# A mixture-of-experts layer on one core: the order of the weight loads from the second pair of experts on

## What was changed

The constant that sets how many of the last pairs have the down loads of t + 1 ahead of the gate-up loads of t + 2 goes from 3 to 14. The first loop then covers pair 0 alone (it covered pairs 0 to 11), and the second covers pairs 1 to 13 (it covered 12 and 13). The code behind the loops, for pair 14, isn't touched; nor are the bytes, the sizes, the buffers or what each load waits for.

```diff
-IN_ORDER = 3
+IN_ORDER = 14
```

## The computation

```python
def reference(x, ...):
    mix = hybrid_mixer(x, ...)
    x = layer_norm(ALPHA * x + mix, ln1_g, ln1_b)
    ffn = moe_ffn(x, ...)
    return layer_norm(ALPHA * x + ffn, ln2_g, ln2_b)

# moe_ffn, for each of the 32 experts e, on the tokens routed to it (xb):
gu = xb @ w_gu[e] + b_gu[e]                       # w_gu[e]: 1024 x 2048
gate = jnp.minimum(gu[:, :1024], 7.0)
up = jnp.clip(gu[:, 1024:], -7.0, 7.0)
act = gate * jax.nn.sigmoid(1.702 * gate) * (up + 1.0)
y = act @ w_dn[e] + b_dn[e]                       # w_dn[e]: 1024 x 1024
out = out.at[tok].add(y * weight)                 # top-4 softmax weight
```

## The kernel as it stood

| | before |
|---|---|
| time, median of 3 | 1120.94 us |
| profiled execution: its own time, its span | 1122.3 us, 1120.2 us |
| granted TensorE clock, mean | 0.991 |
| TensorE matmul busy | 1056.4 us (94%) |
| VectorE, ScalarE busy | 236.9 us (21%), 152.1 us (14%) |
| weight queue (q1) | 425.34 MB, 91.8% of the 16 DMA engines |
| HBM traffic over the span | 380 GB/s |
| chain that ended last, by engine | PE 62%, DMA 31% |

### Profiler output for the unedited kernel

The page is one execution under the profiler, slowest core; times in us unless marked ns, Lnnn a source line. Parts: engine busy times, 40 slices in busy tenths (PEclk is TensorE's granted clock), DMA queues, the critical chain, the costliest instruction groups (busy, mean ns, idle before and its releaser), DMA issues.

```text
span 1120.2 us, 14786 instructions
## 1 busy us (share of the span) xinstructions
PE 1056.4 (94%) x5449; PEld 454.1 (41%) x5450; DVE 236.9 (21%) x727; ACT 152.1 (14%) x318; POOL 20.6 (2%) x50
## 2 busy tenths in 40 slices
PE   8999999989999999999999989999999999999995
PEld 7778644333434342323232233434343334343331
DVE  2454663102111111111101201111111111111023
ACT  2144511010101010101000010101010101011020
POOL 2001110000000000000000000000000000000000
PEclk9999999999999999999999989999999999999998
DMA  9823569779999999999999999999999999999995
GB/s 314 315 85 70 192 282 407 335 318 419 427 426 427 425 427 427 425 427 426 427 426 426 425 396 430 426 426 429 424 428 425 428 423 427 425 424 427 430 389 188
DMA packets 49508, 426.33 MB, mean 381 GB/s; under 512 B 5145, under 2 KB 9034, under 8 KB 16714
## 3 DMA queue, kind: packets, MB, share of 16 engines
q1 hardware_dynamic: 48544, 425.34, 91.8%
q10 hardware_dynamic: 938, 0.64, 0.2%
HBM read 424.91 MB, written 1.05 MB: 380 GB/s over the span
## 4 chain that ended last, share of the span: by engine, by line
PE 62%; DMA 31%; DVE 3%; ACT 1%; issue 1%; ACTq 1%; SPq 0%; DVEq 0%
PE PB L826 60%; DMA WB<-in_w_down_dram 27%; DMA WB<-in_w_gate_up_dram 3%; PE PB L1221 1%; DVE S L1735 1%; DVE S L1739 1%; ACT S L748 0%; ACT WB L800 0%; DVE S L1602 0%; ACTq L572 0%; DVE S L1854 0%; DVE S L1636 0%; PE PB L935 0%; DVE K L1845 0%; DVE X L1641 0%
## 5 line engine op out<-in xcount | busy, mean ns | idle before, releaser
L826 PE MATMUL PB<-WB,S 128*64 128x512 f32 (+5 forms) x3328 | 726.3, 587 | 30.7 <-DMA WB<-in_w_down_dram 25.3
L826 PEld LDWEIGHTS PB<-WB,S 128*64 128x64 f32 (+2 forms) x3328 | 246.1, 139 | 498.8 <-issue 432.7
L826 PE MATMUL PB<-S 32*64 32x512 f32 (+7 forms) x594 | 135.6, 603 | 3.3 <-ACT S L744 1.4
L1735 DVE TENSOR_SCALAR S<-PB 128x512 f32<-128x512 f32 (+1 forms) x34 | 23.5, 691 | 472.3 <-PE PB L826 472.3
L748 ACT ACTIVATE S<-S 128x512 f32<-128x512 f32 x32 | 20.2, 630 | 481.1 <-DVE S L1735 481.1
L1777 DVE COPY S<-PB 64x512 f32<-64x512 f32 x30 | 20.5, 683 | 283.5 <-PE PB L826 283.5
L826 PEld LDWEIGHTS PB<-S 32*64 32x64 f32 (+5 forms) x594 | 38.3, 144 | 73.6 <-issue 66.7
L826 PEld LDWEIGHTS PB<-S,X 128*128 128x128 f32 x512 | 59.7, 192 | 12.5 <-issue 12.1
L826 PE MATMUL PB<-S,X 128*128 128x128 f32 x512 | 63.9, 278 | 0.1
L826 PE MATMUL PB<-S,WB 128*128 128x256 f32 (+1 forms) x320 | 58.2, 382 | 0.5 <-ACT S L582 0.5
L826 PEld LDWEIGHTS PB<-S,WB 128*128 128x128 f32 (+1 forms) x320 | 44.7, 169 | 11.5 <-issue 2.2
(11 more groups left out here) (212 smaller groups left out, 335.7 us busy)
## 6 DMA issues: line engine op xcount, KB each, us to landing
WB<-in_w_gate_up_dram SPq DMA_DIRECT2D x128, 2048.0 KB, 25.6
WB<-in_w_down_dram SPq DMA_DIRECT2D x112, 1024.0 KB, 21.7
S<-in_w_down_dram SPq DMA_DIRECT2D x16, 1024.0 KB, 28.7
WB<-in_w_in_dram SPq DMA_DIRECT2D x3, 2048.0 KB, 15.6
WB<-in_w_in_dram SPq DMA_DIRECT2D x1, 2144.0 KB, 15.3
WB<-in_w_in_dram SPq DMA_DIRECT2D x2, 1024.0 KB, 11.2
WB<-in_w_out_dram SPq DMA_DIRECT2D x2, 1024.0 KB, 10.3
WB<-in_w_out_dram SPq DMA_DIRECT2D x1, 2048.0 KB, 8.0
```

Source lines behind the costliest of these rows:

```text
L826: return mm_(o, l, r, start=start, stop=stop, skip_group_check=True)
L1735: ts(g, gate, LIMIT, None, ALU.min).then_inc(s[g_ok], 1)
```

## On the chip

Change in run time: +2.1%.

| | before | after |
|---|---|---|
| time, median of 3 | 1120.94 us | 1143.70 us (1143.57 to 1145.07) |
| ratio | | 1.0211, 95% interval 1.0198 to 1.0225 |
| profiled execution: time, span | 1122.3, 1120.2 us | 1143.57, 1141.4 us |
| TensorE matmul busy | 1056.4 us | 1057.7 us |
| weight queue (q1) | 425.34 MB, 91.8% | 425.34 MB, 90.1% |

What follows compares the result with a forecast made beforehand. From about 270 us on the weight stream was taken as the bound, at 427 GB/s. The sum was 1120.9 + 16.2 (first block) + 3.5 (second) = 1140.6 us; predicted 1140.5, range 1135 to 1144.5.

Steps and rivals of the forecast that it cites:

- A full weight stream gains nothing by another order: From about 270 us on, with DMA full at 427 GB/s, load order gains nothing; only the queue running dry counts.
- first gap: Behind the extra block in pair 0, no issue until down(2)'s release at 275.31 us: 16 us empty queue, adding 16.2.
- second gap: Behind the second extra block, until new data: 5.4 us dry where before lost 1.9, adding 3.5 us.
- The strongest way to the other side: TensorE releases early enough at both blocks, the queue stays fed, the second's 1.9 us dry vanishes: 1119 us.

## Review

### Why the cause was right and the sum too small

Experts are counted by t, from 0; gate-up(t) and down(t) are TensorE's two stages on expert t. Two experts, 1 and 15, have an extra block, and behind each the forecast saw a gap in the weight stream. Its sum was 1140.6 us (1140.5 was forecast, range 1135 to 1144.5), slower by 19.7 us. Measured were 1143.70 us by the median, slower by 22.8, and a ratio of 1.0211, which on the 1120.94 us of before makes 1144.6. That is at and just beyond the upper end of the range, 1144.5.

**A full weight stream gains nothing by another order: this held.** Between the gaps DMA moved 424 to 430 GB/s in every slice of both kernels. TensorE now waits for gate-up chunks (48.2 us) in place of down chunks (25.3 us). The 22.9 us more aren't a second cause: matmul work is the same (1056.4 and 1057.7 us), so what the stream loses in the gaps comes back later as TensorE's waits. The order by itself costs nothing while the stream is full: with the first four pairs of experts in the old order and ten pairs (4 to 13) in the new, the kernel took only 6.6 us more than before, and all of it is one gap in the stream.

**The main cause.** The program of SyncE issues the loads strictly in turn. With the down loads of t + 1 ahead, the gate-up loads of t + 2 wait for down(t), although their own buffers have been free since gate-up(t). Where TensorE is late, above all behind an extra block, everything queued has been fetched before the next release, and the DMA engines stand empty: 16.3 us in 260 to 280 us, where no load was issued from 251.78 to 274.11, and 8.7 us in 650 to 680 us, where before lost 2.0. This sums to 23.0 us, against 22.8 measured. With the new order only from pair 4 on, the first gap vanished and the cost was 6.6 us. With it only from pair 8 on, right behind the second block, a gap of 16.2 us stood there, and the cost was 16.1 us: fewer changed pairs and a larger loss, so it isn't a cost of each pair. With the tokens beyond 64 of an expert left out, so that there are no extra blocks, the change cost 5.2 us.

**The first gap was sized rightly, its cause only in part.** Forecast were 16.2 us, from the end of the last queued data at 261 us to 2 us behind the next release at 275.31. Measured were 16.3: the data ended near 259.7 and the release came at 274.11, both over 1 us earlier. The forecast laid this gap wholly to the extra block of expert 1. Without extra blocks, 6.0 us of it stay, since at the start of the expert stage TensorE is still behind the stream without any block.

**The second gap was put too small: this is the step that failed.** It was put at 5.4 us, less 1.9 of before, so 3.5 more. It was 8.7 less 2.0, so 6.7 more, and the 3.2 us are nearly all of the miss in the sum. The forecast took 32 us of queued stream from the landing of the last gate-up chunk of expert 15, and against it 3.4 us of matmuls on that chunk, 32 us from there to the release and 2 us to the data. After's rows show both sides off. In 1 us stretches around the gap:

```profile
659.00:660.00 1.00, 1.00 (x11) 1.00 (x11) 0.00 (x0) 0.00 (x0) 0.00 (x0) 1.00 0.91 377
660.00:661.00 1.00, 1.00 (x11) 1.00 (x11) 0.00 (x0) 0.63 (x2) 0.00 (x0) 1.00 0.22 90
...
666.00:667.00 1.00, 1.00 (x8) 0.42 (x6) 0.00 (x0) 0.00 (x0) 0.00 (x0) 1.00 0.00 0
667.00:668.00 1.00, 1.00 (x8) 0.30 (x6) 0.00 (x0) 0.00 (x0) 0.00 (x0) 1.00 0.67 123
668.00:669.00 1.00, 1.00 (x6) 0.29 (x4) 0.00 (x0) 0.00 (x0) 0.00 (x0) 1.00 0.95 295
```

and the timelines of TensorE, VectorE and SyncE:

```profile
629.44 3.65 PE L826 MATMUL PB<-WB,S 128*64 128x512 f32 x16 [1.24 <-DMA WB<-in_w_gate_up_dram]
633.03 1.09 PE L826 MATMUL PB<-S 32*64 32x512 f32 x8
...
634.18 0.69 DVE L1735 TENSOR_SCALAR S<-PB 128x512 f32<-128x512 f32 x1 [14.56 <-PE PB L826]
```

```profile
666.45 3.76 SPq L364 DMA_DIRECT2D WB<-in_w_down_dram  x3
```

TensorE began the last chunk at 629.44 and the stream ended at 660.2, 30.8 us later and not 32: the stream had gone on to later loads for some 1.2 us when the matmuls on the chunk began. From 629.44 to the eviction (VectorE's first instruction on the result) at 634.18 are 4.7 us and not 3.4: the matmuls took 3.65 us, and the bias matmuls (1.09 us) come behind them. To the release at 666.45 they are 37.0 us where 35.4 were reckoned. With 1.2 and 1.6 us more, 5.4 becomes 8.2. Most of the 0.5 us up to 8.7 lies behind the release: the first bytes came about 0.9 us after it, near 667.3, and the slow rise cost some 1.5 us of stream, 2.4 us together where the forecast had 2.

That the 1.2 us is the time from a load's last byte to the semaphore is argued, not shown. The Trainium skill ("DMA: Bandwidth & Descriptors", section "Anatomy of one DMA — SWDGE (gpsimd) path") lays most of a DMA's fixed cost of about 2.0 us to the confirmation that the last byte has landed, for transfers issued by GpSimd. These loads are SyncE's, and no run here measures that confirmation; 1.2 us would be within it.

TensorE's clock isn't behind the miss. Within the second block's work it fell to the lower of its levels, 1.2 GHz, for some 7 us in both kernels: the granted clock was 0.91 and 0.75 in 640 to 650 and 650 to 660 us of after, and 0.78 and 0.88 there before. From the eviction to the release went 32.3 us after and 32.1 before, so the forecast's 32 us had the low clock in them.

**The strongest way to the other side didn't come.** It was that TensorE, no longer held up by down weights, would release early enough and save before's 1.9 us. At the first gap the release was at 274.11 us against 275.31 before, 1.2 us earlier in an execution that was 1.4 us ahead for another reason, TensorE's clock in an earlier stage. At the second it was at 666.45 against 664.47. That is 2.0 us later where the stream itself was some 14 to 15 us behind (16.3 less 1.4), so measured against the stream TensorE did release earlier there, which is why the second gap is the smaller one, but not early enough to keep the queue fed.

**The range was too narrow above.** Both gaps were reckoned as differences of two large times, and both terms that were off in the second made it larger. The range left 3.9 us above the sum, and this one gap took 3.2 of them.

### What to carry to other kernels

When one queue issues all prefetches in program order, put them in the order in which their buffers come free, not in that in which the data is used. An early release behind a late one becomes lost stream time once the consumer is so late that the queue runs empty in between; with the stream full, the order made no difference here. If the stream is the bound, look for the moments at which nothing is queued, and reckon each from the last issue, its bytes at full rate and the next release. A consumer that is fully busy in the gap doesn't excuse it, since the end pays for it later. Read both ends of such a reckoning from rows of the same stretch, the matmuls on the last chunk and the bias matmuls behind them included.

### What the runs showed of the hardware that was not expected

The stream didn't restart at its full rate. After the gap that ended near 667.3 us it ran at 123 and 295 GB/s in the first two stretches of 1 us with data, and at 320 to 360 in the four behind them, before it was near 427 again; its first three loads were issued from 666.45 us on, some 1.7 us apart. The DMA engines weren't idle in this rise: their share was 0.95 at 295 GB/s. The other gaps ended alike, with 180 and 311 GB/s from 275 us on in the same trace, and 188 and 270 from 250 us on in the kernel before. Each of these rises cost some 1.5 us of stream, as 427 less the rate of each 1 us stretch, summed over six of them.

A short dip of TensorE's clock delayed TensorE by the work that it lost. In the profiled execution of the kernel before, TensorE was busy for 3.24 of the 5 us from 190 us, as it waited for an expert's activation, at a granted clock of 1.00; in the next 5 us it was busy throughout at 0.66, a mix of the two levels of 1.2 and 2.4 GHz, and at 1.00 again behind them. 0.34 of 5 us is 1.7 us of work, and down(0) with gate-up(1) took 23.58 us against 21.88 in the changed kernel, where the same work stood and the clock stayed at 1.00. The order of the loads isn't the reason: with the change only from pair 4 or from pair 8 on, the loads that wait for gate-up(1) went out at 222.64 and 222.15 us, as in the changed kernel (222.03) and not as before (223.62). That execution of before took 1122.3 us where the median is 1120.94. That the dip makes this difference is likely, as TensorE set the pace just there, but wasn't tried.
